# FoX attention pairs with values stationary and heads in column halves, gate matmuls between the turns of each step, and shorter Pool operations in the modulation

### What is the reference?

```python
mod = jax.nn.silu(c) @ w_ada[l] + b_ada[l]            # 6 x 1024 values
...
# per block of 128 queries, causal; cum is the cumulative log of the forget gate
logits = jnp.einsum('bqhe,bkhe->bhqk', q[:, s0:s1], k[:, :s1]).astype(jnp.float32) * scale
logits = logits + cum[:, :, s0:s1, None] - cum[:, :, None, :s1]
p = jax.nn.softmax(jnp.where(causal, logits, -jnp.inf), axis=-1)
outs.append(jnp.einsum('bhqk,bkhe->bqhe', p.astype(v.dtype), v[:, :s1]))
...
merged = gate_a * (ya @ w_branch_a) + gate_b * (yd @ w_branch_b)
x = x + g1 * (merged @ w_out)
```

### What was edited?

In the FoX pairs the values of one head (64 columns) are now the stationary operand and `probT` moves (128 columns); head 0 writes partitions 0 to 63 of the PSUM bank and head 1 partitions 64 to 127, block by block in alternation. The result lies with features on partitions at once, so the turn of y (`turn_y`, `y_out`, `y_pair`) is gone. The reciprocals of the denominators are spread along the partitions by two small matmuls per step, DVE copies them (`rden_row`) and multiplies. In every FoX step half of the gate matmuls now stand between the two turns (before: only from step 4 on). In `pool_ada_bg` the operations of 2048 and 1024 columns are cut to 512 columns, nine operations in place of five. In early pairs DVE's `dve_ada_bg` comes ahead of `norm(3)`.

```diff
@@ -181,7 +181,7 @@
         probT = [at(f"probT{i}", [P, NT, P], F32, RB + 16 * KB + i * 4096) for i in range(2)]
         square = at("square", [P, HALF], F32, RB + 24 * KB)
         rs_head = at("rs_head", [P, HALF], F32, RB + 26 * KB)
-        y_pair = at("y_pair", [P, NT, P], F32, RB + 28 * KB)
+        rden_row = at("rden_row", [P, P], F32, RB + 28 * KB)
 
         qkT_hi = [at(f"qkT_hi{i}", [P, T], F32R, RS + i * 4096) for i in range(2)]
         dil_lo = [at(f"dil_lo{i}", [P, T], F32R, RY + i * 4096) for i in range(2)]
...
@@ -376,8 +376,12 @@
                 pool.wait_ge(bg_pe, done - 1)
             by_k = silu_c[:, :].unsqueeze(2).to_broadcast([P, KT, 256])
             for step, (out_, a, b, op) in enumerate((
-                    (w[:, :, :], w[:, :, :], by_k, ALU.mult),
-                    (w[:, 0:4, :], w[:, 0:4, :], w[:, 4:8, :], ALU.add),
+                    (w[:, 0:2, :], w[:, 0:2, :], by_k[:, 0:2, :], ALU.mult),
+                    (w[:, 2:4, :], w[:, 2:4, :], by_k[:, 2:4, :], ALU.mult),
+                    (w[:, 4:6, :], w[:, 4:6, :], by_k[:, 4:6, :], ALU.mult),
+                    (w[:, 6:8, :], w[:, 6:8, :], by_k[:, 6:8, :], ALU.mult),
+                    (w[:, 0:2, :], w[:, 0:2, :], w[:, 4:6, :], ALU.add),
+                    (w[:, 2:4, :], w[:, 2:4, :], w[:, 6:8, :], ALU.add),
                     (w[:, 0:2, :], w[:, 0:2, :], w[:, 2:4, :], ALU.add),
                     (total[:, :], w[:, 0, :], w[:, 1, :], ALU.add),
                     (total[:, :], total[:, :], bg_b[n % 2][:, :], ALU.add))):
@@ -922,28 +926,36 @@
                 if u == 0 and g > 0 and jp % 2 == 0:
                     pe.wait_ge(val_ld, VAL_LOADS[g])
                 for b in range(kw // P):
-                    if g < 0:
-                        v = v_fox[:, heads0 // 2, b, a * E:(a + 1) * E]
-                    else:
-                        v = v_dil[:, k0 // P + b, (2 * (jp % 2) + a) * E:(2 * (jp % 2) + a + 1) * E]
+                    v = v_dil[:, k0 // P + b, (2 * (jp % 2) + a) * E:(2 * (jp % 2) + a + 1) * E]
                     mm = nc.tensor.matmul(bank[:, 4, a * E:(a + 1) * E], probT[u % 2][:, b, :], v,
                                           start=(b == 0), stop=(b == kw // P - 1))
                 mm.then_inc(pv_pe, 1)
 
-            def turn_y(n):
-
-                pe.wait_ge(y_ok, 16 * jp + 4 * n + 4)
-                for i in range(2):
-                    mm = nc.tensor.transpose(bank[:, 4, i * P:(i + 1) * P], y_pair[:, 2 * n + i, :], ident)
-                mm.then_inc(yT_pe, 1)
+            def values_turned(q):
+
+
+                for u in (2 * q, 2 * q + 1):
+                    for n, _ in turns[u]:
+                        G = gbase[jp] + n
+                        pe.wait_ge((pT_act, pT_dve)[G % 2], G // 2 + 1)
+                pe.wait_ge(y_ok, 16 * jp + 2 * q)
+                for b in range(q + 1):
+                    for a in range(2):
+                        h = slice(a * E, (a + 1) * E)
+                        nc.tensor.matmul(bank[h, 4, 0:P], v_fox[:, heads0 // 2, b, h], probT[a][:, b, :],
+                                         start=(b == 0), stop=(b == q))
+                pe.wait_ge(rden_ok, 16 * (jp - 6) + 2 * q + 2)
+                i = 2 * q % 4
+                for a in range(2):
+                    mm = nc.tensor.matmul(bank[a * E:(a + 1) * E, 4, P:2 * P], rden[:, i + a:i + a + 1].to_broadcast([P, E]),
+                                          ident, start=True, stop=True)
+                mm.then_inc(pv_pe, 2)
 
             early = g <= 0
             pe_gate(jp, -3)
             proj(0)
             if jp:
                 pe.wait_ge(y_ok, 16 * jp)
-            if jp > 6:
-                pe.wait_ge(yT_ok, 4 * (jp - 6))
             for n in range(1, 4):
                 proj(n, n - 1)
             if jp == 6:
@@ -963,22 +975,18 @@
             if jp == 6:
                 pe.wait_ge(mrg_ev, 2)
             for q in range(NT):
-                turned = g < 0 and q in (2, 4, 6)
-                first = gate_quotas[jp][q] // 2 if g < 0 and q >= 4 else 0
+                between = gate_quotas[jp][q] // 2 if g < 0 else 0
                 if q + 1 < NT:
                     scores(q + 1)
                 turn(2 * q)
-                if turned:
-                    turn_y(q // 2 - 1)
-                pe_gate(jp, q, first)
+                pe_gate(jp, q, between)
                 turn(2 * q + 1)
-                pe_gate(jp, q, gate_quotas[jp][q] - first)
-                if turned:
-                    pe.wait_ge(yT_ok, 4 * (jp - 6) + q // 2)
-                values(2 * q)
-                values(2 * q + 1)
-            if g < 0 and jp < 9:
-                turn_y(3)
+                pe_gate(jp, q, gate_quotas[jp][q] - between)
+                if g < 0:
+                    values_turned(q)
+                else:
+                    values(2 * q)
+                    values(2 * q + 1)
 
         def act_pair(act, jp, j):
             g = group_of_pair(jp)
...
@@ -1069,8 +1077,6 @@
                 exps(1)
             for q in range(NT):
                 copies(2 * q)
-                if g < 0 and q in (2, 4, 6):
-                    y_out(act, jp, q // 2 - 1)
                 copies(2 * q + 1)
                 if q + 1 < NT:
...
@@ -1168,19 +1167,15 @@
                 nc.vector.reciprocal(rden[:, i:i + 2], denom[:, i:i + 2]).then_inc(rden_ok, 2)
 
             def result(q):
-                i = 2 * q % 4
-                src = bank[:, 4, 0:P].rearrange("p (a e) -> p a e", a=2)
                 dve.wait_ge(pv_pe, 16 * jp + 2 * q + 2)
                 if g < 0:
-                    if q == 0 and jp > 6:
-                        dve.wait_ge(yT_pe, 4 * (jp - 6))
-                    dve.wait_ge(rden_ok, 16 * (jp - 6) + 2 * q + 2)
-                    nc.vector.tensor_tensor(y_pair[:, q, :].rearrange("p (a e) -> p a e", a=2), src,
-                                            rden[:, i:i + 2].unsqueeze(2).to_broadcast([P, 2, E]),
+                    nc.vector.tensor_copy(rden_row[:, :], bank[:, 4, P:2 * P]).then_inc(rden_row_ok, 1)
+                    dve.wait_ge(rden_row_ok, 8 * (jp - 6) + q + 1)
+                    nc.vector.tensor_tensor(y_f[jp - 6][:, q * P:(q + 1) * P], bank[:, 4, 0:P], rden_row[:, :],
                                             ALU.mult).then_inc(y_ok, 2)
                 else:
                     nc.vector.tensor_copy(rec[jp % 2][:, q, :].rearrange("p (a w) -> p a w", a=2)[:, :, 0:E],
-                                          src).then_inc(y_ok, 2)
+                                          bank[:, 4, 0:P].rearrange("p (a e) -> p a e", a=2)).then_inc(y_ok, 2)
 
             norm(0)
             split(0)
@@ -1195,9 +1190,9 @@
             minimum(0)
             minimum(1)
             if early:
+                dve_ada_bg(dve, j)
                 norm(3)
                 split(3)
-                dve_ada_bg(dve, j)
             def extras(q):
                 if q in (1, 2, 3, 4) and j + 1 < len(jobs):
                     dve_split(dve, j + 1, [q - 1])
...
@@ -2181,12 +2175,8 @@
 
             pe.wait_ge(min_ok, 160)
             pe_gates(0, (0,))
+            pe_gates(0, (1,))
             pe.wait_ge(y_ok, 160)
-            for i in range(2):
-                mm = nc.tensor.transpose(bank[:, 4, i * P:(i + 1) * P], y_pair[:, 6 + i, :], ident)
-            mm.then_inc(yT_pe, 1)
-            pe_gates(0, (1,))
-            pe.wait_ge(yT_ok, 16)
             pe.wait_ge(gate_ev, 4 * KT)
             for f in range(1, KT):
                 pe_gates(f)
```

More of the change, by code:

```diff
@@ L297, in build @@
         qkT_hi_ok, qkT_lo_ok = sems("qkT_hi_ok qkT_lo_ok")
-        qk_pe, min_ok, exp_ok, turn_pe, pT_act, pT_dve, pv_pe, rden_ok, y_ok, yT_pe, yT_ok = sems(
-            "qk_pe min_ok exp_ok turn_pe pT_act pT_dve pv_pe rden_ok y_ok yT_pe yT_ok")
+        qk_pe, min_ok, exp_ok, turn_pe, pT_act, pT_dve, pv_pe, rden_ok, rden_row_ok, y_ok = sems(
+            "qk_pe min_ok exp_ok turn_pe pT_act pT_dve pv_pe rden_ok rden_row_ok y_ok")
         rec_st = sems("rec_st0 rec_st1")
@@ L366, in bg_chunks @@
             return range(n0, n0 + bg_of.get(j, 0))
-        BG_STEPS = 5
+        BG_STEPS = 9
         def pool_ada_bg(pool, n):
@@ L1086, in act_pair @@
                         act.wait_ge(pv_pe, 144)
-                        act.wait_ge(yT_ok, 4)
+                        act.wait_ge(y_ok, 112)
                     elif q == 6:
                         act.wait_ge(qk_pe, 160)
-                        act.wait_ge(yT_ok, 12)
+                        act.wait_ge(y_ok, 144)
                     act_y_hi(Y_EARLY[q])
@@ L1094, in act_pair @@
                 act_gate_split(jp, q)
-            if g < 0 and jp < 9:
-                y_out(act, jp, 3)
             act_gate_sigmoid(jp, NT - 1)
[L1099 to L1102, removed]
         def dve_pair(dve, jp, j):
@@ L1272, in dve_o_lo @@
                     V.wait_ge(gate_st[i], 16 * 2 * KT)
-                V.wait_ge(yT_pe, 16)
```

(6 more changed lines are left out.)

### Where does the old version spend its time?

One profiled execution on the slowest core, in us unless ns is written; L12 is line 12 of the kernel. 1 busy time (PEld: TensorE's weight loads), 2 busy tenths in 40 slices (PEclk: granted clock), 3 DMA queues, 4 the chain that ended last, 5 costly groups with the idle time before them and its releaser, 6 DMA issues.

```text
span 1748.5 us, 26058 instructions
## 1 busy us (share of the span) xinstructions
PE 1602.6 (92%) x8542; PEld 1315.1 (75%) x8542; DVE 1066.4 (61%) x1619; ACT 963.4 (55%) x1523; POOL 358.8 (21%) x332
## 2 busy tenths in 40 slices
PE   5999999999999899999999994699999999999990
PEld 2778787787779778878888884587888878888770
DVE  1543515242433352533567357699999999999966
ACT  2544525443452254654642032488888888888852
POOL 0162545253300000000000000122323323223210
PEclk8899999999899999999999995799999999999995
DMA  9224251253212312010156113799999999999957
GB/s 343 75 90 127 79 175 58 76 157 97 82 40 88 111 31 67 15 60 37 49 172 242 59 73 121 255 354 372 367 368 366 369 374 382 375 370 373 368 196 295
DMA packets 157171, 336.97 MB, mean 193 GB/s; under 512 B 19107, under 2 KB 79679, under 8 KB 156452
## 3 DMA queue, kind: packets, MB, share of 16 engines
q1 hardware_dynamic: 141512, 300.78, 47.9%
q0 software_dynamic: 15008, 34.94, 5.7%
q10 hardware_dynamic: 572, 0.19, 0.0%
HBM read 313.66 MB, written 38.96 MB: 202 GB/s over the span
## 4 chain that ended last, share of the span: by engine, by line
PE 73%; DVE 11%; issue 5%; DMA 5%; ACT 4%; SPq 1%; DVEq 0%; ACTq 0%; POOLq 0%; POOL 0%
PE bank L1364 27%; PE bank L680 13%; PE bank L596 10%; PE bank L705 6%; PE bank L929 5%; DMA e_raw<-in_w 3%; DVE e_lo L1352 3%; PE bank L911 3%; PE bank L893 3%; PE bank L872 2%; ACT e_hi L1346 2%; DVE xT_lo L1424 1%; DMA ada_w<-in_w_ada 1%; PE bank L1397 1%; DVE gw_lo L635 1%
## 5 line engine op out<-in xcount | busy, mean ns | idle before, releaser
L1352 DVE TENSOR_TENSOR e_lo<-e_raw,e_hi 128x1024 fp32r<-128x1024 f32 x376 | 444.0, 1223 | 20.3 <-ACT e_hi L1346 18.6
L1346 ACT ACTIVATE e_hi<-e_raw 128x1024 fp32r<-128x1024 f32 x384 | 393.7, 1054 | 72.0 <-DMA e_raw<-in_w 52.4
L1364 PE MATMUL bank<-e_hi,xT_hi 128*128 128x512 f32 x512 | 207.9, 406 | 15.9 <-DVE xT_lo L1424 15.9
L1364 PE MATMUL bank<-e_hi,xT_lo 128*128 128x512 f32 x512 | 201.8, 394 | 0.0
L1364 PE MATMUL bank<-e_lo,xT_hi 128*128 128x512 f32 x512 | 200.9, 392 | 0.0
L680 PE MATMUL bank<-h_hi,qk_hi 128*128 128x512 f32 x320 | 139.9, 437 | 4.1 <-DVE qk_lo L460 4.1
L1550 POOL COPY idx_now<-slot_tok 128x1 int32 (+1 forms) x32 | 15.6, 487 | 621.6 <-DVE slot_tok L1684 590.9
L1364 PEld LDWEIGHTS bank<-e_hi,xT_hi 128*128 128x128 f32 x512 | 97.1, 190 | 47.5 <-issue 21.8
L680 PE MATMUL bank<-h_hi,qk_lo 128*128 128x512 f32 x320 | 127.0, 397 | 0.0
L680 PE MATMUL bank<-h_lo,qk_hi 128*128 128x512 f32 x320 | 126.9, 396 | 0.0
L1563 POOL COPY dst_now<-slot_dst 128x1 int32 (+1 forms) x32 | 40.4, 1262 | 387.8 <-DVE y_e L1469 387.8
(11 more groups left out here) (300 smaller groups left out, 3560.4 us busy)
## 6 DMA issues: line engine op xcount, KB each, us to landing
e_raw<-in_w SPq DMA_DIRECT2D x384, 512.0 KB, 5.5
bg_w<-in_w_ada POOLq DMA_DIRECT2D x16, 1024.0 KB, 5.6
qk_raw<-in_w_in SPq DMA_DIRECT2D x20, 512.0 KB, 6.2
ada_w<-in_w_ada SPq DMA_DIRECT2D x4, 2048.0 KB, 17.8
gw_raw<-in_w_in SPq DMA_DIRECT2D x32, 256.0 KB, 3.0
g_tmp<-d_gate SPq DMA_DIRECT2D x8, 1024.0 KB, 4.9
y_slot<-d_y SPq DMA_DIRECT2D x16, 512.0 KB, 9.5
xt<-in_x SPq DMA_DIRECT2D x4, 1024.0 KB, 15.5
```

What stands on the lines that cost most here:

```text
L1346: A.activation(e_hi[i][:, :, :], e_raw[place % 6][:, :, :], ACT.Copy).then_inc(e_hi_ok, 5 if first and i == 7 else 1)
L1352: V.tensor_tensor(e_lo[i][:, :, :], e_raw[place % 6][:, :, :], e_hi[i][:, :, :].bitcast(F32), ALU.subtract).then_inc(e_lo_ok, 1)
L1364: mm = nc.tensor.matmul(dst, lhs[a], rhs[b], start=first and n == 0, stop=last and n == 2)
```

### What were the times without the change?

| | |
|---|---|
| time, median of 3 runs | 1750.78 us (1742.35 to 1751.75) |
| time of the profiled execution | 1750.3 us |
| its span | 1748.5 us |
| PE busy, whole span | 1602.6 us (92%) |
| PE busy in 650 to 720, 720 to 790, 790 to 860 us (FoX pairs) | 69.56, 69.46, 69.46 us, granted clock 1.00 |
| DVE busy in the same stretches | 26.84, 28.05, 27.47 us |
| ACT busy in the same stretches | 36.92, 35.44, 35.88 us |
| Pool multiplication of 128x2048, 16 of them | 3600 ns each |
| Pool idle while it waited for PE's L395 | 145.9 us |
| DVE split qk_lo of 128x512: mean in 90 to 590 us, and in 590 to 860 us | 1193 ns, 672 ns |

### What was predicted before the run?

TensorE was taken to set the pace in the FoX pairs. Net 23 us there plus about 5 us from Pool took 1750.8 less 28 to about 1723 us, 1707 to 1744 in 8 of 10 cases.

### Faster or slower?

Run time went down by 1.6%.

The changed kernel takes 1718.24 us in the median of 4 runs (1713.62 to 1722.81); the kernel before took 1746.57 us beside it (4 runs). The ratio is 0.9837, with a 95% interval of 0.9812 to 0.9862: 28 us faster. The profiled execution has a span of 1716.6 us, against 1748.5.

What follows compares the result with a forecast made beforehand.

Steps and rivals of the forecast that it cites:

- 23 for FoX: FoX pairs: net us saved from faster values and no turn of y, less reciprocals and copy waits.
- 5 for Pool: While Pool works: operations of a quarter the length shorten TensorE's worst waits for VectorE's splits, about 5 us saved.
- Values and reciprocals: FoX pairs: values take half of 64.5 us, 32 saved; two small reciprocal matmuls a step add 7 us.
- argument from the modulation matmuls: Start of kernel: 16 column-quarter instructions in 2.53 us, two full-width in 1.02, so column groups overlap; FoX values halve.
- The rest of the FoX stage: FoX pairs: turn of y saves some 4 us plus about 2 of waiting; waits for probabilities lose 8 us.
- The turn of y: FoX pairs: its removal saves 16 times 0.25 us, some 4 us, and about 2 us of waiting beside it.
- The wait for the copies of the second head: FoX steps: values need both heads' probabilities before starting; 0.2 to 0.3 us a step, 8 us lost.
- The way to a slower kernel: FoX values: column halves don't overlap, values keep 64 us, reciprocals 14 and copy waits 8 added; near 1762 us; slower 0.07.

### Why the forecast held in its sum and missed in two of its terms

The main cause of the 28 us is that two things got shorter which have nothing to do with each other: VectorE's splits of weights are no longer held for as long as Pool's longest operation, and the FoX value products of two heads run at the same time in two halves of TensorE's columns. With Pool's short operations alone the kernel took 0.9876 of its time before, 22 us less; with the FoX part alone 0.9931, 12 us less. The forecast of 28 us had the right sum from the wrong shares, 23 for FoX and 5 for Pool: two errors of opposite sign happened to cancel, which is luck.

**Pool (forecast 5 us, measured 11 to 20 in the dilated stage): the step that failed.** The mechanism was right, its size was not. A split with two SBUF inputs that started beside Pool's multiplication of 2048 columns took 3.82 us in place of 0.68. It ended 0.55 us after the multiplication, and so did, in all eight traces, each of 84 splits of over 1.3 us after the Pool operation beside which it had started: Pool's operation holds the split until it is over. With Pool's operations cut to 1024 columns the longest split took 2.88 us, cut to 512 columns 1.79 us. Between the first q/k product and the FoX stage the two executions with long operations took 498.1 and 492.8 us, the five with operations of 512 columns 478.5 to 481.8, and the one with 1024 columns 483.1. TensorE's waits for splits fell from 12.7 to 6.0 us, which is the 5 us of the forecast and a little more. What the forecast left out is what follows a wait: behind one of 3.1 us the granted clock fell from 0.99 to 0.50, the 1.2 GHz level, for ten us, and 6.8 us of full-speed work were lost. Over the stage the shortfall of the clock (one minus the granted share, summed over windows of 25 us) was 12.0 us before and 3.5 us after; 7.0 with the FoX part alone, and 0.0 to 3.5 in the other kernels with shorter operations. 6.7 us of waits and 8.5 us of clock make 15.2 of the 16.3 us between the two traces. The swap of two VectorE operations in the early pairs, which is also part of the change, has no share that shows: with Pool's part alone the stage was as short (481.2 us).

**Values and reciprocals (forecast 32 less 7 us): right.** A value instruction passed every 0.112 us before and every 0.055 us after. The forecast's argument from the modulation matmuls, that column groups overlap, held. With the same instructions, but all of head 0 before all of head 1, one passed every 0.109 us within a head and the FoX stage took 299.7 us in place of 283.5. The narrower loads alone account only for the step from 0.112 to 0.109; the overlap halves the time. The order costs 16 us and not the full 31 (576 times 0.054) because the heads still overlap where one follows the other, 0.35 us in a step of eight blocks. The Trainium skill, "TensorE: Matmul & The Clock Gate", section "Why this matters for your kernels", says that small-M matmuls run concurrently when each puts its output at PSUM partitions of a distinct column group, with 2.38 times the speed for three tiles of 32 with 512 columns. By that rule, the runs agree: for two halves of 64 with 128 columns they show 0.109 against 0.055 us, 2.0 times. Without the two matmuls of each step that spread the reciprocals the FoX stage was 6.4 us shorter, where the forecast had 7. Counted from start to start over the whole stage, values and reciprocals together took 68.4 us before and 44.4 after, 24 us less, where the forecast had 25.

**The rest of the FoX stage (forecast 2 us lost, measured 11): mis-sized.** The stage shortened by 13.3 us and not by 23. The turn of y was worth 2.8 us from start to start and not 6. The wait for the copies of the second head was put at 8 us, but the gate matmuls with the waits behind them took 12.0 us more; everything else took 1.6 us more. The values of both heads now start only when the copies of both are there, and 10.0 us more than before pass directly ahead of them, from the last instruction before them to their first. In the steps of five and seven blocks the values of the third pair started 0.44 and 0.55 us later than in an unbroken row; the forecast had 0.2 to 0.3. About 0.1 us of that is not a wait for copies, as it passes in steps without a wait too (3 us in 32 steps). Before the change the values of head 0 covered the copy of head 1; the alternation that brings the overlap takes this cover away. That is read from the traces: no run took the waits alone away. With the gate matmuls of the first four steps put back to where they were, the stage was 2.4 us shorter, so a part of the loss is their new place.

**The start.** The profiled execution of the changed kernel reached its first value product 4.7 us earlier, which neither part explains: Pool's changed operations begin later. Kernels with operations of 512 columns reached it at 52.6, 52.7, 52.9, 54.4 and 56.9 us, the one with 1024 columns at 54.1, those with long ones at 57.3 and 57.4. In those at 57.3, 57.4 and 56.9 us the granted clock was 0.50 from 30 to 40 us, in those at 52.6 to 52.9 it was 0.81 or 0.82. It differs by 4.3 us between executions with the same Pool operations. Its cause was not found, and it is not counted with the gain of either part; but the 22 us with Pool's short operations alone are of the whole kernel, and the profile of that run has 4.4 us of them in the start and 16.9 in the dilated stage.

**The way to a slower kernel** (halves that do not overlap, 1762 us) did not come about: the column halves do overlap for matmuls of 128 columns. Had they not, the kernel would hardly have been slower than before, as Pool's part is larger than was thought: with the heads in series it took 1735 us, and without their overlap at the change of heads (0.35 us in each of 32 steps) that would be 1746 by estimate, where the kernel before took 1749.

### What carries over to other kernels?

Long background operations on Pool held VectorE's subtractions with two SBUF inputs until the Pool instruction beside which they started had ended, so what counts is the length of its single operations: cut them, even if their sum grows (here from 173 to 189 us in the stage). Price a wait of TensorE of some us at the wait and at what the granted clock shows behind it, by windows, not by the wait alone. Two heads whose outputs are 64 wide belong in the two column halves in alternation; look for the cover that the alternation takes away, since both heads' inputs must be there before the first product starts. Read the pace of a stream of matmuls from single starts: an average over a step in which two streams overlap at their change comes out too short (here 29 instructions in 2.71 us, 0.093 each, where one stream alone has 0.109).

### What did the runs show of the hardware?

- A VectorE subtraction of 128x512 with two SBUF inputs took 0.68 us alone and up to 3.82, 2.88 and 1.79 us beside Pool operations of at most 2048, 1024 and 512 columns. All 84 splits of over 1.3 us in the eight traces ended 0.55 us after the Pool instruction beside which they had started. A copy out of PSUM beside a busy Pool kept its 0.28 us.
- After a 3.1 us wait the same point of the program ran at a granted clock of 0.50 for ten us in one execution and at 0.66 for five us in another; this alone moves the stage by some 5 us.
- Float32 products with 64 stationary and 128 moving columns passed every 0.055 us in alternating column halves and every 0.109 us in one half, and matmuls of another kind slipped in between when they wrote the other half.
